# Layer 0's mixer of experts and layer 1's norm and projection: tokens swapped, the last gathered pairs moved beside the projection; adaLN loads in another order

**Trace summary.** One profiled execution on the slowest core, in us unless ns is written; L12 is line 12 of the kernel. 1 busy time (PEld: TensorE's weight loads), 2 busy tenths in 40 slices (PEclk: granted clock), 3 DMA queues, 4 the chain that ended last, 5 costly groups with the idle time before them and its releaser, 6 DMA issues. The chain is left out here.

```text
span 3838.2 us, 42298 instructions
## 1 busy us (share of the span) xinstructions
PE 3100.9 (81%) x14243; PEld 2040.7 (53%) x14243; DVE 2622.6 (68%) x4874; ACT 685.3 (18%) x1714; POOL 1232.1 (32%) x951
## 2 busy tenths in 40 slices
PE   7949887987698797798766977788599877987974
PEld 3414674876465565565523455587466544654641
DVE  3696762796677778767783055488686777777687
ACT  1102000144111111111111033124311111111111
POOL 2611000094343343343340010047334333433433
PEclk8979898998899998899998999899799989999987
DMA  6516013022999999999992101203599999999997
GB/s 230 191 44 224 5 46 110 2 99 116 393 405 387 384 410 376 380 410 382 383 414 102 66 2 44 111 23 119 216 402 410 385 378 389 399 383 377 411 380 294
DMA packets 266704, 986.79 MB, mean 257 GB/s; under 512 B 19741, under 2 KB 86999, under 8 KB 198671
## 3 DMA queue, kind: packets, MB, share of 16 engines
q0 software_dynamic: 78112, 553.68, 35.4%
q1 hardware_dynamic: 126000, 399.25, 27.1%
q10 hardware_dynamic: 62400, 31.46, 2.8%
HBM read 948.64 MB, written 35.68 MB: 256 GB/s over the span
## 5 line engine op out<-in xcount | busy, mean ns | idle before, releaser
L2010 POOL DMA_INDIRECT pages<-in_uv,pages x512 | 826.3, 1614 | 1297.6 <-DVEq L2040 1165.1
L2291 PE MATMUL banks<-h_chan,u_ring 128*128 128x256 f32 x4096 | 966.3, 390 | 281.0 <-ACT h_tok L2190 203.4
L2291 PEld LDWEIGHTS banks<-h_chan,u_ring 128*128 128x128 f32 x4096 | 793.8, 196 | 516.6 <-issue 319.3
L2049 DVE CUSTOM_DVE_ANT_0 pages<-pages,h_tok 128x1024 f32<-128x1024 f32 x512 | 618.6, 1221 | 346.0 <-DMA pages<-in_uv,pages 345.1
L2038 DVE SCALAR_TENSOR_TENSOR gain_row<-pages,gain_row 128x1024 f32<-128x1024 f32 x508 | 652.5, 1284 | 60.5
L2319 PE MATMUL banks<-mod_rows,h_tok 128*128 128x512 f32 x1024 | 469.5, 602 | 51.0 <-DVE h_tok L1895 51.0
L2319 PE MATMUL banks<-mod_rows,h_chan 128*128 128x512 f32 x1024 | 471.7, 604 | 38.4 <-DVE h_chan L1895 38.4
L1998 POOL TENSOR_SCALAR mod_rows<-c_rows,mod_rows 128x128 f32<-128x128 f32 x320 | 282.5, 900 | 289.5 <-ACTq L2157 214.7
L2319 PEld LDWEIGHTS banks<-mod_rows,h_tok 128*128 128x128 f32 x1024 | 197.0, 193 | 255.1 <-issue 249.2
L2319 PEld LDWEIGHTS banks<-mod_rows,h_chan 128*128 128x128 f32 x1024 | 196.7, 193 | 247.3 <-issue 241.5
L2172 ACT ACTIVATE pages<-pages 128x2 f32<-128x2 f32 x256 | 52.0, 203 | 1406.6 <-DVEq L2051 1406.6
(11 more groups left out here) (287 smaller groups left out, 2714.6 us busy)
## 6 DMA issues: line engine op xcount, KB each, us to landing
u_ring<-in_uT SPq DMA_DIRECT2D x256, 512.0 KB, 14.3
mod_rows<-in_uv SPq DMA_DIRECT2D x256, 512.0 KB, 14.8
pages<-in_ada_w SPq DMA_DIRECT2D x16, 2048.0 KB, 8.0
gate_grid<-pages SPq DMA_DIRECT2D x16, 2048.0 KB, 6.3
pages<-in_peer_w_q SPq DMA_DIRECT2D x8, 2048.0 KB, 14.1
mod_rows<-gate_grid ACTq DMA_DIRECT2D x30, 512.0 KB, 29.9
cond<-gate_grid ACTq DMA_DIRECT2D x30, 512.0 KB, 34.3
pages<-in_diff_w_qkv SPq DMA_DIRECT2D x6, 2048.0 KB, 8.0
```

What stands on the lines that cost most here:

```text
L2010: pool.indirect_dma_start(uv[s], None, uv_tab, bass.IndirectOffsetOnAxis(ap=experts[:, slot:slot + 1], axis=0))\
L2049: dve.tensor_tensor_reduce(out=row_u, in0=row_u, in1=core.h[:, GATHERED[slot // SLOTS], :], scale=1.0, scalar=0.0, op0=ALU.mult, op1=ALU.a ...
L2291: last = pe.matmul(core.psum[:, 4 + i % G_RING, 0:DT], u_tiles[:, i % U_RING, d, :], core.hT[:, d, SPLIT:S], start=(d == 0), stop=(d == KD ...
```

**Starting point.**

| what | value |
|---|---|
| median of 3 runs | 3843.84 us (3842.27 to 3844.59) |
| profiled execution, its own time | 3839.97 us |
| its span in the trace | 3838.2 us |
| busy: PE, PEld, DVE, ACT, POOL | 3100.9, 2040.7, 2622.6, 685.3, 1232.1 us |
| read from HBM, written | 948.64 MB, 35.68 MB |
| mean rate | 256 GB/s |
| software queue (gathers and GpSimd's loads) | 553.68 MB, 35.4% of 16 engines |
| queue of SyncE and ScalarE | 399.25 MB, 27.1% |

**Task.**

```python
def peer(h, w_q, subkeys, u_tab, v_tab):
    ...
        e = (jnp.take_along_axis(i1, top_i // PEER_TOPK, axis=-1) * PEER_KEYS
             + jnp.take_along_axis(i2, top_i % PEER_TOPK, axis=-1))
        gate = jax.nn.softmax(top_s.astype(jnp.float32), axis=-1).astype(hb.dtype)
        act = jax.nn.gelu(jnp.einsum('thkd,td->thk', u_tab[e], hb), approximate=False) * gate
        return jnp.einsum('thk,thkd->td', act, v_tab[e])
...
    for l in range(DEPTH):
        mod = cond @ ada_w[l] + ada_b[l]
        sh1, sc1, g1, sh2, sc2, g2 = jnp.split(mod, 6, axis=-1)
        h = modulate(x, norm_mix_g[l], sh1, sc1)
        ...
            y = diff_attention(h, positions, diff_w_qkv[o], diff_lq1[o], diff_lk1[o],
                               diff_lq2[o], diff_lk2[o], diff_subln_g[o], lambda_init) @ diff_w_out[o]
        x = x + g1[:, None, :] * y
        h = modulate(x, norm_ffn_g[l], sh2, sc2)
        x = x + g2[:, None, :] * peer(h, peer_w_q[l], peer_subkeys[l], peer_u[l], peer_v[l])
```

**Patch.** The dense tokens become blocks 0 and 1, the gathered ones blocks 2 and 3, in both layers. In layer 0 (`front`) every eighth tile of the loop has no pair, so 14 pairs are left behind the last tile. Beside them the norm and the projection of the dense blocks are done, with weights loaded into pages 8 to 11, and with six pages for the gathers from slot 224 on. The later norm and projection then do only blocks 2 and 3, and load the projection's weights again. In the first mixer GpSimd issues two of VectorE's loads in each of its turns, where it issued one.

```diff
+            def next_piece(n):
+
+                if n < PIECES // 2:
+                    pool.wait_ge(piece_used, n - 1)
+                    load_piece(n)
+
             for n in range(PIECES // 2):
-                if n + 2 < PIECES // 2:
-                    pool.wait_ge(piece_used, n + 1)
-                    load_piece(n + 2)
+                next_piece(2 * n + 2)
                 pool.wait_ge(piece_loaded[2], 16 * (n + 1))
                 pool.tensor_tensor(own_piece, own_piece, over(core.cond_column, [P, KD, PIECE], 2), ALU.mult)
                 pool.drain()
+                next_piece(2 * n + 3)
                 for half in (KD // 2, KD // 4, KD // 8):
                     pool.tensor_tensor(own_piece[:, 0:half, :], own_piece[:, 0:half, :], own_piece[:, half:2 * half, :],
                                        ALU.add)
...
     def evacuate(act, c, s, width):
-        for b in range(TB):
+        for b in GATHERED:
             cols = slice(c * COLS, (c + 1) * COLS) if isinstance(c, int) else bass.ds(c * COLS, COLS)
             act.copy(qkv[:, b, cols], core.psum[:, TB * s + b, :])
-    weight_stream(core, stream, token_products(core, core.hT), evacuate, engine="scalar", after_pair=sine,
+    weight_stream(core, stream, token_products(core, core.hT, GATHERED), evacuate, engine="scalar", after_pair=sine,
                   beside=beside)
...
-GATHERED, DENSE = (0, 1), (2, 3)
+GATHERED, DENSE = (2, 3), (0, 1)
+GATHERED_TOKENS = slice(GATHERED[0] * P, GATHERED[0] * P + SPLIT)
+DENSE_TOKENS = slice(DENSE[0] * P, DENSE[0] * P + DT)
+LAST_SLOTS = 224
+LATE_PAGES = (7, 0, 1, 2, 3, 13)
+PACE = 8
...
+def dense_plan(front):
 
 
 
     plan, pair = [], EARLY
     for n in range(E_TILES):
-        now = [pair] if pair < PAIRS else []
+        now = [pair] if pair < PAIRS and not (front and n % PACE == PACE - 1) else []
         pair += len(now)
         plan.append(now)
     return plan, pair
...
+    front = l == 0
+    first_choice, first_slot = GATHERED[0] * QUARTERS, GATHERED[0] * SLOTS
+    slots = len(GATHERED) * SLOTS
+    page_of = [LATE_PAGES[(n - LAST_SLOTS) % len(LATE_PAGES)] if front and n >= LAST_SLOTS else (n + 4) % UV_SLOTS
+               for n in range(slots)]
+    uses = [page_of[:n].count(page_of[n]) for n in range(slots)]
+    last_use = [max((m for m in range(n) if page_of[m] == page_of[n]), default=None) for n in range(slots)]
...
                 i = n + RUN
                 if i < E_TILES:
                     load_u(i)
+                if front and n == E_TILES - V_RING:
+                    sp.wait_ge(g_done, E_TILES)
+                    for dst, src in ((next_gain, row(A["norm_mix_g"][1])),
+                                     (next_shift, core.later[:, 0:D].broadcast_to([P, D])),
+                                     (next_scale, core.later[:, D:2 * D].broadcast_to([P, D]))):
+                        sp.dma_start(dst, src).then_inc(rows_loaded, 16)
+            if front:
+                sp.wait_ge(chosen, TB * QUARTERS)
+                for c in range(qkv_chunks):
+                    if c >= RING:
+                        sp.wait_ge(qkv_done, c - RING + 1)
+                    sp.dma_start(qkv_ring[:, c % RING, :, :], qkv_w[:, :, c * COLS:(c + 1) * COLS])\
+                      .then_inc(qkv_loaded[c % RING], 16)
...
-            for slot in range(len(GATHERED) * SLOTS):
-                s = slot % UV_SLOTS
+            for slot in range(slots):
                 if slot in (4, 6):
                     pool.wait_ge(stored[(slot - 4) // 2], 16 * (DT // CHUNK // 2))
                 if slot % QUARTER_SLOTS == 0:
-                    pool.wait_ge(chosen, turn[slot // QUARTER_SLOTS] + 1)
-                if slot >= UV_SLOTS:
-                    pool.wait_ge(uv_free, slot - UV_SLOTS + 1)
-                pool.indirect_dma_start(uv[s], None, uv_tab,
-                                        bass.IndirectOffsetOnAxis(ap=experts[:, slot:slot + 1], axis=0))\
-                    .then_inc(uv_loaded[s], 16)
+                    pool.wait_ge(chosen, turn[first_choice + slot // QUARTER_SLOTS] + 1)
+                if last_use[slot] is not None:
+                    pool.wait_ge(uv_free, last_use[slot] + 1)
+                elif slot >= LAST_SLOTS:
+                    pool.wait_ge(gates_ready, TB * QUARTERS)
+                at = first_slot + slot
+                pool.indirect_dma_start(core.page(page_of[slot]), None, uv_tab,
+                                        bass.IndirectOffsetOnAxis(ap=experts[:, at:at + 1], axis=0))\
+                    .then_inc(uv_loaded[page_of[slot]], 16)
...
-                pair(p)
-                due(p)
-            dve.wait_ge(v_used, E_TILES)
-            for b in DENSE:
+            def add_dense(b):
+
                 first = 2 * DENSE.index(b)
                 y = core.psum[:, first:first + 2, :]
                 dve.tensor_tensor(y, y, gate2_halves, ALU.mult)
                 dve.drain()
                 xb = core.x[:, b, :].rearrange("p (a b) -> p a b", a=2)
-                dve.tensor_tensor(xb, xb, y, ALU.add)
+                dve.tensor_tensor(xb, xb, y, ALU.add).then_inc(x_ready, 1)
+
+            def next_norm(step):
+
+                if step == 0:
+                    dve.wait_ge(squares, 1)
+                    dve.tensor_scalar(stat, stat, 1.0 / D, NORM_EPS, ALU.mult, ALU.add).then_inc(var_ready, 1)
+                if step == 1:
+                    dve.wait_ge(root, 1)
+                    dve.reciprocal(rstd, rstd)
+                    dve.drain()
+                    for b in DENSE:
+                        dve.scalar_tensor_tensor(core.h[:, b, :], core.x[:, b, :], rstd[:, b:b + 1], next_gain,
+                                                 ALU.mult, ALU.mult)
+                        dve.drain()
+                        dve.tensor_tensor(core.h[:, b, :], core.h[:, b, :], next_shift, ALU.add).then_inc(normed, 1)
+
+            if front:
+                dve.wait_ge(rows_loaded, 48)
+                dve.scalar_tensor_tensor(next_gain, next_scale, 1.0, next_gain, ALU.add, ALU.mult)
+                dve.wait_ge(v_used, E_TILES)
+                for b in DENSE:
+                    add_dense(b)
+                dve.drain().then_inc(y_taken, 1)
+            for p in range(after_dense, PAIRS):
+                pair(p)
+                due(p)
+                if front:
+                    next_norm(p - after_dense)
+            if not front:
+                dve.wait_ge(v_used, E_TILES)
+                for b in DENSE:
+                    add_dense(b)
             add_values(PAIRS - 1)
...
+            def take_qkv(c):
+
+                act.wait_ge(qkv_done, c + 1)
+                act.wait_ge(uv_free, LAST_SLOTS)
+                for b in DENSE:
+                    act.copy(qkv_view(core)[:, b, c * COLS:(c + 1) * COLS], core.psum[:, 2 * (c % RING) + b, :])
+                act.drain().then_inc(qkv_read, 1)
+
+            if front:
+                for b in DENSE:
+                    act.wait_ge(x_ready, b + 1)
+                    act.activation(core.h[:, b, :], core.x[:, b, :], ACT.Square, accum_out=stat[:, b:b + 1])
+                act.drain().then_inc(squares, 1)
             for p in range(after_dense, PAIRS):
                 weigh(p)
                 due(p)
+                step = p - after_dense
+                if front and step == 0:
+                    act.wait_ge(var_ready, 1)
+                    act.activation(rstd, stat, ACT.Sqrt).then_inc(root, 1)
+                if front and step == 1:
+                    for b in DENSE:
+                        act.wait_ge(front_turned, b + 1)
+                        act.copy(core.hT[:, :, b * P:(b + 1) * P],
+                                 core.psum[:, 4 + 2 * b:6 + 2 * b, :].rearrange("p a (k t) -> p (a k) t", t=P))
+                    act.drain().then_inc(hT_ready, 1)
+                if front and step > 2 and step % 2 == 1:
+                    take_qkv((step - 3) // 2)
+            if front:
+                for c in range((PAIRS - after_dense - 2) // 2, qkv_chunks):
+                    take_qkv(c)
...
+            if front:
+                pe.wait_ge(g_read, E_TILES)
+                for b in DENSE:
+                    pe.wait_ge(normed, b + 1)
+                    for k in range(KD):
+                        last = pe.transpose(core.psum[:, 4 + 2 * b + k // 4, k % 4 * P:(k % 4 + 1) * P],
+                                            core.h[:, b, k * P:(k + 1) * P], core.ident[:, :])
+                    last.then_inc(front_turned, 1)
+                pe.wait_ge(hT_ready, 1)
+                pe.wait_ge(y_taken, 1)
+                for c in range(qkv_chunks):
+                    pe.wait_ge(qkv_loaded[c % RING], 16 * (c // RING + 1))
+                    if c >= RING:
+                        pe.wait_ge(qkv_read, c - RING + 1)
+                    for b in DENSE:
+                        for k in range(KD):
```

(83 more changed lines are left out.)

15 lines of the change are left out of this document (7 added, 8 removed).

**After the run.** Change in run time: -1.2%.

The kernel after takes 3800.27 us (median of 4 runs, 3794.54 to 3811.08), beside 3844.22 us of before in the same runs. The ratio is 0.9884, with a 95% interval of 0.9868 to 0.9901: 44 us less, where 83 were forecast and 54 was the least that the range allowed. The profiled execution took 3794.54 us, its span is 3792.7.

What follows compares the result with a forecast made beforehand. Transfers were taken to bound the dense loop and TensorE the new stretch behind it. Dense loop -55, stretch +86, norm -7, projection -82 and first mixer -25 sum to -83 us: 3761 us, range 3735 to 3790.

Steps and rivals of the forecast that it cites:

- The transfers set the pace of the dense loop: Layer 0's expert mixer: transfers, at DMA share 0.96 and 383 GB/s, bound the loop; taking 14 pairs out saves 55 us.
- it kept three of the 14 pairs' gathers in the loop: Dense loop: gathers still run about three pairs ahead, so 11 x 5.4 = 59 us go, counted as 55.
- Half of the projection moves: Layer 1's start: the remaining projection is 82 us shorter and the remaining norm about 7.
- TensorE sets the end of the new stretch: Behind layer 0's last tile: 108 us where 22 were, 86 longer; pairs, sums and norm take 88, gathers and weights about 90.
- Two loads per turn: First mixer: VectorE's adaLN load waits, about 38 us in all, mostly go; 25 us saved after some loss in the convolution.
- what sharing with GpSimd gives back: First mixer's convolution: sharing, at 1.06 us an operation against 0.70 alone, returns some of the 38 us, leaving 25 saved.
- The strongest way to slower: Dense loop bound by PE shortens by nothing, pairs and projection run in sequence: about +60, 3905 us; chance of slower 0.03.

**Why the prediction had the direction and not the size.**

The change made the kernel faster by 44 us, ratio 0.9884 (0.9868 to 0.9901), where 83 us were forecast and 54 was the least of the range. The gains came as described. Taking 14 of the 128 gathered pairs (a pair is two slots, a slot the rows of one expert for each of 128 tokens) out of the dense loop shortened it by 69 us, from 1015 to 946. Half of layer 1's projection, done earlier, is 83 us less of it later, 84 for 167. The new order of the adaLN loads saves 12. Of this 131 us are paid by one new stretch, from layer 0's last value product to layer 1's norm, in which the pairs left behind run beside the projection of the dense blocks. It grew from 22 to 153 us, where it was put at 108. That is the main cause of the outcome: in that stretch VectorE waited 42 us for gathers, and the projection began 31 us later than forecast. Against the forecast the stretch cost 45 us more and the first mixer 12 more; the dense loop gave 14 more, and the other stages 6 more.

- "The transfers set the pace of the dense loop, and it gets 55 us shorter." The pace held: over the whole loop 394 GB/s before and 391 after. The size was off, and to the good, for a reason that the forecast had wrong: it kept three of the 14 pairs' gathers in the loop, issued ahead. In fact the loop issued 215 gathers where it had issued 247, 16 pairs or 34 MB fewer, and when it ended only one of the pairs that VectorE had yet to begin was issued ahead. About 30 MB less crossed in it (1015 us at 394 GB/s against 946 at 391), as the projection's first two loads of weights took part of the gathers' place. The bytes that the loop was spared came into the next stretch. TensorE had more room than feared: it was busy for 858 us of 946.

- "Half of the projection moves, 82 us, and half of the norm, 7." It held, with 83 and 5 us. A chunk of two blocks took 13.7 us where one of four took 27.5.

- "TensorE sets the end of the new stretch: 24 us until the projection begins, 82 for it and 2 behind it, 108 in all; the pairs take 88, gathers and weights about 90." This step failed, in each of its parts. The projection began 55 us behind the last value product, since VectorE still had three pairs of the loop to do and first read the dense result at 1959 us, 30 us after it lay ready. It then took 90 us, 6.4 of them waits for weights. The pairs were 17 and not 14, and they were priced at 5.35 us, VectorE's pace with the rows already there: 17 of these, the 13 us for sums and norm, and 42 us of waiting for gathers make 146. They ended at 2081, 7 us behind the projection, and so they and not TensorE set the end. The bytes were 48 MB (47.88 up to 2072) and not 36; at 400 GB/s that is 120 us and not 90.

- Why the gathers were late: from slot 224 on there are six pages for them in another order, and a gather can be issued only when the slot five or six ahead of it has been used. GpSimd, which issues them, waited 84 us for pages. So the transfers ran at 286 GB/s in the first 69 us of the stretch and were full, at 396, in the next 71; 14 us of VectorE's waits lie in the first part and 28 in the second. With eight pages to the end these waits fell from 42 to 3.5 us.

- No single one of these was worth its own time, which the runs show more plainly than the trace. Starting the dense sums 25 us earlier left the ratio at 0.9883. With eight pages it was 0.9875, because VectorE now waited 26 us for ScalarE, which had to take a chunk of the projection that TensorE had not finished before it could give the next pair's weights. With eight pages, earlier sums and later takes of the chunks together, the pairs ended 26 us earlier; but TensorE then waited 23.5 us for the projection's weights, which landed 26.7 us after their issue where they had taken 16.6, and the ratio was 0.9868. With four of the six loads of these weights, 8.4 MB, left out alone it was 0.9874. Only both together gave 0.9796, 78 us less than before. That kernel leaves out bytes that the forecast had counted and uses two chunks' weights for all six, and its early products do not reach layer 1, so it does not show that the forecast gain could be had. It shows what held the stretch: the order in which pages, sums and chunks were handed on, and the loads of the weights. Whether of these loads it is the bytes, or that a load is asked for only when the chunk two before it has been used, stays open.

- "Two loads per turn save 25 us in the first mixer." The direction held, and the size was 12 us, measured with this part alone (3835.17 us against 3845.44, ratio 0.9969). The waits did go: the adaLN pieces were through at 137 us and not 172. The mis-sized term is what sharing with GpSimd gives back. GpSimd still worked at its own pieces, until 222 us where it had been 204, and VectorE's convolution now ran beside them for 80 us and not 28. Of its 120 operations 28 overlapped arithmetic of GpSimd, and these took 2.03 us in the mean where the others took 0.75; before, only 11 did. Of the 35 us by which the convolution started earlier, 22 went there. The forecast had set 1.06 us beside GpSimd against 0.70 alone, but these are two different operations, the smaller one of the pieces and that of the convolution. The Trainium skill, in "SBUF — State Buffer", section "Who interferes with whom", says that a VectorE instruction with two inputs in SBUF contends with a GpSimd instruction that reads SBUF; the trace agrees, with 2.03 us against 0.75 for the same operation.

- The strongest way to slower, a dense loop bound by TensorE, did not come: the loop shortened by 69 us.

Some 7 us less than before lie in stages that the change hardly touches. The runs of one kernel spread by up to 22 us here, and nothing was tried on them.

**What to carry to other kernels.**

Work moved out of a loop that transfers bound is not free of them elsewhere: add up all the bytes of the new stretch, from the count at which the consumer really stands and not the loop's index, and set that sum beside each engine's. Where two chains share rings, a queue and an in-order engine, look at each wait's total after every edit. A wait that vanishes while the time stays has been handed on, and only freeing all the holders together shows what the move is worth. And when an engine is let go earlier, ask what it will then run beside.

**What the runs showed of the hardware.**

- The loads of the weights and the gathers are issued by SyncE and by GpSimd, and they slow each other. A load of 2 MB landed 8.0 us after its issue in the median where the projection ran by itself (before), 16.6 beside the gathers of after, and 26.7 in the kernel with eight pages, earlier sums and later takes. A gather landed after 9.2 us in the median in this stretch of after, and after 7.8 with four of the loads of weights left out. In the kernel with the 26.7 us all transfers together ran at 411 GB/s from 1930 to 1958. The Trainium skill, in "DMA: Bandwidth & Descriptors", section "Queues, rings and completion order", says that each transfer engine goes round-robin between the queue rows that it has work for; the landing times agree with such sharing, and no run here tells it from another kind.
- A VectorE operation on two inputs of 128x512 took 0.75 us by itself. The 28 that overlapped GpSimd's arithmetic took 2.03 us in the mean, and one that began while an operation of GpSimd of 3.91 us ran took 3.93 and ended behind it. Over all of GpSimd's work, from 141 to 222 us, the mean was 1.32, though GpSimd computed for only some 11 of each 17 us.
- A long pause of TensorE costs more than itself. After 16.5 us without work the granted clock was 0.58 in the next 6 us, with 8 matmuls done, and 1.00 in the 6 behind them, with 15; 0.50 is the level of 1.2 GHz and 1.00 that of 2.4. That is the kernel with eight pages, earlier sums and later takes: the six chunks of its projection, 82 us of work, took 113, 23.5 of them waits for weights and some 7 the lower clock.
